# Moving the last group's activation split to GpSimd, and its norm steps later in TensorE's order

### What is the reference?

```python
def mixer_block(h, ...):
    outs = jnp.stack([short_conv_mixer(...), nsa_mixer(...), gla_mixer(...), gmlp_mixer(...)], axis=2)
    outs = rms_norm(outs, grp_gain.reshape(N_MIXERS, GROUP_WIDTH))
    return outs.reshape(B, S, D_MODEL) @ w_o

def first_block(x, ...):
    for l in range(DEPTH):          # DEPTH = 2
        ...
        y = mixer_block(h, ...)
        x = x + gt1 * rms_norm(y, norm_g[l, 1])
        h = rms_norm(x, norm_g[l, 2]) * (1.0 + sc2) + sh2
        y = jnp.square(jax.nn.relu(h @ w_up[l])) @ w_down[l]
        x = x + gt2 * rms_norm(y, norm_g[l, 3])
```

### What does the change do?

In the attention phase TensorE takes the sums of group 1 behind the first half of the third slot instead of ahead of it, and the spread behind the second half instead of between the halves. ScalarE's root and VectorE's reciprocal go ahead of the split of the following slot's weights. The split of group 1's activations leaves ScalarE and VectorE; the output stage's GpSimd program (`split_acts`) makes it, with the two normalizations as its signals.

```diff
-            last = rows_no[following[0]]
@@ TensorE
+                rows_half(pe, slots[2], 0, y_of, fresh=False)
                 sums(3, 0, 0, True).then_inc(*gsum.one())
-                rows_half(pe, slots[2], 0, y_of, fresh=False)
+                rows_half(pe, slots[2], 1, y_of, fresh=False)
                 pe.wait_ge(*grc.at(2))
                 spread_group(3, 2, 0, True)
-                rows_half(pe, slots[2], 1, y_of, fresh=False)
@@ ScalarE
                 squares(3)
+                act.wait_ge(*gsum.at(2))
+                act.activation(gr[:, 6:8], PS[:, 0, 0:2], ACT.Sqrt, bias=cst("eps"), scale=1.0 / 256).then_inc(*grt.one())
                 for n in following:
                     split_hi(act, n)
-                act.wait_ge(*gsum.at(2))
-                act.activation(gr[:, 6:8], PS[:, 0, 0:2], ACT.Sqrt, bias=cst("eps"), scale=1.0 / 256).then_inc(*grt.one())
-                act.wait_ge(acts_lo.sem, 2 * last)
-                for g in range(2):
-                    act.wait_ge(*on.at(7 + g))
-                    act.activation(asp[:, last % 2, 0, g, :], oT[:, 2 + g, :], ACT.Copy).then_inc(*acts_hi.one())
@@ VectorE
+                dve.wait_ge(*grt.at(2))
+                dve.reciprocal(gr[:, 6:8], gr[:, 6:8]).then_inc(*grc.one())
                 for n in following:
                     split_lo(dve, n)
-                dve.wait_ge(*grt.at(2))
-                dve.reciprocal(gr[:, 6:8], gr[:, 6:8]).then_inc(*grc.one())
                 normed(3, 2, 0)
-
-                dve.wait_ge(acts_lo.sem, 2 * last)
-                for g in range(2):
-                    dve.wait_ge(acts_hi.sem, 2 * last + g + 1)
-                    dve.tensor_tensor(asp[:, last % 2, 1, g, :], oT[:, 2 + g, :], asp[:, last % 2, 0, g, :].bitcast(F32),
-                                      ALU.subtract).then_inc(*acts_lo.one())
+            state["mixed"] = [on.at(7), on.at(8)]
@@ build
-                outputs(blk, l, mixed, acts_split=1, fresh=False)
+                outputs(blk, l, mixed, acts_ready=state.pop("mixed"), fresh=False)
```

### Where does the old version spend its time?

The page is one execution under the profiler, slowest core; times in us unless marked ns, Lnnn a source line. Parts: engine busy times, 40 slices in busy tenths (PEclk is TensorE's granted clock), DMA queues, the critical chain, the costliest instruction groups (busy, mean ns, idle before and its releaser), DMA issues. The chain is left out here.

```text
span 1611.4 us, 28191 instructions
## 1 busy us (share of the span) xinstructions
PE 1516.3 (94%) x12038; PEld 1485.3 (92%) x12038; DVE 1084.0 (67%) x1451; ACT 750.0 (47%) x1016; POOL 412.4 (26%) x395
## 2 busy tenths in 40 slices
PE   4999899998999999999997879999999997999998
PEld 4999899998998999998997869999999996999998
DVE  7878597796557497796766556776468754465544
ACT  3545465434646365434775234444354443354432
POOL 0123020693121020594001220200329502220022
PEclk9998799998999799998999979999989998999999
DMA  9773389795341469796441004877548771446550
GB/s 395 308 300 139 111 306 343 284 340 203 115 191 63 153 257 360 284 341 221 154 171 43 1 33 147 318 288 262 183 160 294 269 270 53 183 162 218 215 192 27
DMA packets 47212, 336.69 MB, mean 209 GB/s; under 512 B 5360, under 2 KB 5744, under 8 KB 6768
## 3 DMA queue, kind: packets, MB, share of 16 engines
q1 hardware_dynamic: 46224, 333.03, 55.5%
q10 hardware_dynamic: 864, 1.87, 0.3%
HBM read 333.83 MB, written 1.05 MB: 208 GB/s over the span
## 5 line engine op out<-in xcount | busy, mean ns | idle before, releaser
L432 DVE TENSOR_TENSOR weights_hi_lo<-ring,weights_hi_lo 128x1024 fp32r<-128x1024 f32 x426 | 552.3, 1319 | 302.9 <-ACT weights_hi_lo L425 301.8
L425 ACT ACTIVATE weights_hi_lo<-ring 128x1024 fp32r<-128x1024 f32 x426 | 444.4, 1058 | 501.5 <-PE PS L537 277.8
L537 PE MATMUL PS<-hi,weights_hi_lo 128*128 128x256 f32 x3200 | 522.5, 286 | 14.5 <-ACT hi L652 12.4
L537 PEld LDWEIGHTS PS<-hi,weights_hi_lo 128*128 128x128 f32 x3200 | 447.4, 194 | 17.9 <-issue 14.8
L836 PE MATMUL PS<-acts_hi_lo,weights_hi_lo 128*128 128x256 f32 x3264 | 396.4, 284 | 8.2 <-DVE weights_hi_lo L432 8.0
L836 PEld LDWEIGHTS PS<-acts_hi_lo,weights_hi_lo 128*128 128x128 f32 x3264 | 392.8, 191 | 9.3 <-issue 8.6
L763 POOL CAST acts_hi_lo<-arena 128x256 fp32r<-128x256 f32 x144 | 135.6, 942 | 835.7 <-PE PS L836 419.9
L537 PE MATMUL PS<-lo,weights_hi_lo 128*128 128x256 f32 x1600 | 324.7, 285 | 0.0
L443 DVE CUSTOM_DVE_ANT_0 ring<-ring,cond 128x1024 f32<-128x1024 f32 x192 | 253.6, 1359 | 0.0
L537 PEld LDWEIGHTS PS<-lo,weights_hi_lo 128*128 128x128 f32 x1600 | 251.4, 193 | 0.0
L537 PE MATMUL PS<-weights_hi_lo,hi 128*128 128x256 f32 x1248 | 203.5, 285 | 1.2 <-ACT hi L652 1.2
(11 more groups left out here) (349 smaller groups left out, 1117.9 us busy)
## 6 DMA issues: line engine op xcount, KB each, us to landing
ring<-in_stream_dram SPq DMA_DIRECT2D x313, 1024.0 KB, 4.9
constS<-in_const_dram SPq DMA_DIRECT2D x1, 1856.0 KB, 8.6
cond<-in_rows_dram SPq DMA_DIRECT2D x2, 512.0 KB, 5.2
arena<-in_x_dram ACTq DMA_DIRECT2D x1, 1024.0 KB, 11.3
smallS<-in_small_dram SPq DMA_DIRECT2D x1, 883.0 KB, 13.4
out_dram<-arena ACTq DMA_DIRECT2D x2, 256.0 KB, 2.5
out_dram<-arena SPq DMA_DIRECT2D x2, 256.0 KB, 3.3
constS<-in_const_dram SPq DMA_DIRECT2D x1, 320.0 KB, 14.7
```

The lines of the kernel that those rows point to most:

```text
L425: act.activation(wsp[:, g % 2, 0, at:at + HALF], ring[:, n % RING, at:at + HALF], ACT.Copy).then_inc(*ready.one())
L432: dve.tensor_tensor(wsp[:, g % 2, 1, at:at + HALF], ring[:, n % RING, at:at + HALF], wsp[:, g % 2, 0, at:at + HALF].bitcast(F32), ALU.subt ...
L537: mm = pe.matmul(o, lhs, rhs, start=k + g + j == 0, stop=k == KD - 1 and j == 2, skip_group_check=True)
```

### How long did it take before?

| | |
|---|---|
| median of 3 runs | 1613.15 us (1611.26 to 1613.34) |
| the profiled execution: its own time | 1613.15 us |
| its span | 1611.4 us |
| PE busy / PEld busy | 1516.3 us (94%) / 1485.3 us (92%) |
| DVE busy | 1084.0 us (67%) |
| ACT busy | 750.0 us (47%) |
| POOL busy | 412.4 us (26%) |
| mean granted TensorE clock | 0.950 |

### What happened to the run time?

New time over old: 1.0098, so slower.

The changed kernel took 1626.89 us (median of 4 runs, 1625.90 to 1629.82), the kernel before 1612.20 us in the same comparison (4 runs, 1608.74 to 1613.34). The ratio is 1.0098, with a 95% interval of 1.0077 to 1.0118: slower by 0.98%, about 15 us.

A forecast was written before the change was run, and what follows sets the result against it. The prediction took TensorE to set the pace at the end of the first two layers' mixers: products 5.7 us later plus 1.4 us cold, about 7 us a layer, 14 us for two, giving 1627 us, range 1620 to 1633.

The forecast's parts named there:

- That TensorE sets the pace there, and that nothing covers the chain any more: End of the mixers, first two layers: TensorE bounds; with the spread behind the half slot, nothing on TensorE covers what follows.
- GpSimd's 4.2 us, taken from mean durations: Split of the activations on GpSimd: a cast and a subtraction per half, 0.94 and 1.17 us on average, in a row.
- The 0.8 us allowed for VectorE being busy with weights ahead of the normalization: After the spread: VectorE may still be subtracting weights, 2.36 us of them put behind the root; 0.8 us allowed.
- The 1.4 us a layer for a cold TensorE: Output products after the wait: TensorE's clock is low, as in 25 matmuls taking 4.70 us; adds 1.4 us.
- The sum of 7 us a layer: End of the mixers, first two layers: later products plus cold TensorE cost about 7 us a layer, 14 us for two.
- 5.7: Start of the output products: near 181.7 instead of 175.93, some 5.7 us later, before the cold TensorE is added.
- That a later stage might absorb the pause: Strongest way to no loss: GpSimd far below its mean, later stages already held by VectorE; about 1614 us; within 0.2% 0.05.

### Why was the prediction right, and which of its terms were off?

The main cause, measured: in each of the two layers TensorE stands for 4.97 us between the last half slot and the output products, waiting for GpSimd's last subtraction, and then multiplies at half clock for a while. The change took the work that used to cover the chain (spread, normalization, split) from behind the spread, and it made the chain longer by giving the split to GpSimd. 9.93 us of waits and 3.96 us of slower products are 13.89 us; the whole loss is 15.8 us by the ratio, with an interval of 12.4 to 19.0.

**That TensorE sets the pace there, and that nothing covers the chain any more: right.** Before, TensorE went from the half slot to the products without a gap. With its old order put back, and the split left on GpSimd, the wait fell from 4.97 to 1.15 us a layer and the kernel took 1618.21 us, 0.22% over before. With the new order and the split back on ScalarE and VectorE the wait was 2.08 us. So neither the order nor the split alone costs what both cost: with the old order the half slot hid 2.85 us of the chain, and the GpSimd split is what makes the chain longer than that. The kernel with the old split took 1614.23 us, with an interval of -0.18 to 0.27% around before, though its profiled execution spent 5.94 us more, in both layers together, between the attention's last transposes and the output stage's norm; 4.15 us of that are the waits. Why its whole time shows so little of it is not explained. The root and the reciprocal stood at their new place in both of these kernels, so the price of that part is not shown.

**GpSimd's 4.2 us, taken from mean durations: the sum was right, and the mean hid what it is made of.** The mean cast took 0.94 us and the mean subtraction 1.17 us; the two casts and two subtractions of a layer's split took 4.20 us here. But they were 0.40, 1.58, 1.39 and 0.73 us: quick when alone, two to three and a half times as long while VectorE subtracted weights. With VectorE's weight subtractions held back until GpSimd was done, the four took 2.34 us, the wait fell to 3.11 us and the kernel took 1623.03 us. That a mean over the whole kernel fitted these four is therefore in part luck. The Trainium skill, page "SBUF — State Buffer", section "Who interferes with whom", states that a VectorE instruction with two inputs in SBUF contends with a GpSimd instruction that reads SBUF. The trace agrees: VectorE's subtraction reads two SBUF tiles, and beside it GpSimd's middle two instructions take 1.58 and 1.39 us instead of 0.72 and 0.40, and VectorE's pair 2.90 us instead of 2.36.

**The 0.8 us allowed for VectorE being busy with weights ahead of the normalization: too much.** The prediction thought that the root's place would push the two subtractions into the way. ScalarE loaded its table for the root at 168.45, ahead of the sums, and the root ran as soon as they ended (173.02); the subtractions, 2.36 us from 174.27, ended at 176.63. The spread ended at 176.37 and the first normalization began at 176.54: at most 0.17 us lay between.

**The 1.4 us a layer for a cold TensorE: right in kind, too small, and taken from a row that shows something else.** The products took 5.48 and 4.48 us instead of 3.00, so 1.98 us a layer on average. With the pause filled by 36 matmuls of no use, they started as late as in the changed kernel but took 3.10 us at a granted clock of 1.00, and the two layers were 3.8 us shorter together. The prediction took its 1.4 us from 25 matmuls in 4.70 us at 528 us of the kernel before and called them matmuls behind a pause. No pause stands ahead of them: the rows show TensorE busy without a break from 519.99 to 533.05 us, at a mean granted clock of 0.61. So the cost at half clock was read rightly, but not what brings it on.

**The sum of 7 us a layer: about right, 7.52 and 6.64 us from the attention's last transposes to the output stage's norm.** Counted from those transposes, the products started 5.02 and 5.14 us later than before, not 5.7, mainly since the allowance for VectorE was hardly needed; by the clock of the trace it is 5.41 us in layer 0 (181.34 against 175.93), of which 0.39 us stem from ahead of the transposes. The cold cost about 2.0 us instead of 1.4. The two misses cancel, so that the sum fits as well as it does is luck.

**That a later stage might absorb the pause: nothing shows it.** The whole loss by the ratio, 12.4 to 19.0 us, leaves little room for that beside the 13.89 us counted in the two layers. The changed kernel's profiled execution did make up 4.75 us in one place between the two layers, but by a higher clock: the 73 matmuls from 519.99 us that the kernel before needed 13.06 us for took 8.31 us there.

### What carries over to other kernels?

Where an engine sets the pace, look at what it has left to do between giving a result away and needing the answer; moving the hand-over to the end of its work lays the whole round trip open, even if no instruction is added. A split of work given to an engine that was idle should be costed beside what its neighbour does at that moment (here 2.34 us alone, 4.20 us beside VectorE), and a pause of TensorE should be costed with the matmuls behind it (here 1.5 to 2.5 us for a pause of 5).

### What did the runs show of the hardware that was not expected?

The clock does not answer to the length of a pause alone. With the pause filled but for its last 0.72 us, and with TensorE's old order, which left 1.15 us, the 24 products ran at full rate in both layers (3.10 to 3.11 us). With the new order and the split on ScalarE and VectorE they did so in one layer (3.10 us behind a pause of 2.08 us) and not in the other (4.63 us behind 2.07). With VectorE held back they were slow in both (4.23 and 4.31 us behind 3.11 us), and in the changed kernel, behind 4.97 us, they differed by a microsecond (5.48 and 4.48 us). Nor need the clock fall within the pause. With VectorE held back it stood at 1.00 through the pause of layer 0 and fell only while the products ran, to 0.68 on average (the third number from the end is the granted clock):

```profile
175.50:178.60 3.10, 0.01 (x1) 0.00 (x0) 1.05 (x4) 0.71 (x1) 2.18 (x4) 1.00 0.53 169
178.60:182.90 4.30, 4.28 (x26) 4.28 (x27) 2.36 (x2) 1.34 (x4) 0.00 (x0) 0.68 0.47 156
```

A spell at half clock also comes without a pause, in work that the change does not touch, and it falls at another place in another execution. Before the change, TensorE was busy through all of these 8 us of layer 1 (length, then its busy time), and the clock fell all the same:

```profile
520.00:528.00 8.00, 8.00 (x48) 8.00 (x48) 4.27 (x5) 2.34 (x3) 0.00 (x0) 0.64 0.36 133
```

The half slot that followed, just ahead of the attention's last transposes, ran at about half rate (24 matmuls in 4.96 us); in the kernel after, its row in the timeline is

```profile
533.89 3.09 PE L780 MATMUL PS<-acts_hi_lo,weights_hi_lo 128*128 128x256 f32 x24
```

In layer 2 it went the other way. Two stretches of equal length in the same stage, of before and then of after:

```profile
830.00:870.00 40.00, 36.44 (x302) 35.83 (x302) 20.84 (x32) 28.34 (x34) 0.00 (x0) 1.00 0.31 106
```

```profile
841.00:881.00 40.00, 37.74 (x288) 37.47 (x287) 16.76 (x23) 26.80 (x32) 0.00 (x0) 0.91 0.30 107
```

At a clock of 0.91 instead of 1.00, 288 matmuls were done instead of 302. The spell in layer 1 alone was worth 4.75 us. Whether such spells make up the spread of the 24 runs of the kernel before, 1607.19 to 1622.64 us, is not shown; in either case it takes the rows of one stretch to see an effect of 2 or 3 us.
